# A routing table built on chip, experts in fixed order, and a down product in split passes

## The chip, the core and the metric

The kernel runs on one core of a Trainium2 chip. The core has TensorE (PE, matrix products into PSUM), VectorE (DVE), ScalarE (ACT), GpSimd (POOL) and SyncE (SP), which here issues nearly all DMA transfers. The metric is the device time of one execution in microseconds. TensorE's clock is 2.4 GHz, or 1.2 GHz where the profile's granted clock reads 0.5.

## What is computed

One decoder block on 2048 tokens of width 1024, all in float32. A token-mixing half (dilated attention beside a state-space layer, merged by gates) is followed by a mixture of experts:

```python
h = rms_norm(x, g_pre_ffn) * (1.0 + sc2) + sh2
g_sel = top_k(hf @ w_rg + b_rg, 1)                   # one of 4 groups
top_v, top_i = top_k(e_in, 2)                        # two of its 8 experts
weights = g_gate * softmax(top_v)
# rows of each expert padded to whole blocks of MOE_BLOCK = 128
row_tok = zeros((cap,)).at[dest].set(tok_flat[order])
xb = hf[row_tok].reshape(n_blocks, 128, d)
yb = (silu(xblk @ w1[e]) * (xblk @ w3[e])) @ w2[e]   # for each block, its expert e
out = zeros((n_tok, d)).at[row_tok].add(yb * row_w[:, None])
x = x + gt2 * rms_norm(out, g_post_ffn)
```

There are 32 experts, w1 and w3 are 1024 x 512 and w2 is 512 x 1024, so each matrix of an expert is 2 MB. The 4096 assignments of these inputs need 49 blocks.

## The kernel before

The program runs in stages with a barrier of all engines between them: modulation, projection, state-space layer, attention, merge (`stage_merge`), routing (`stage_route`), experts (`stage_experts`), output (`stage_output`). Inside a stage each engine has its own instruction list, in the order in which the code writes it, and engines meet at semaphores. Each engine's wait holds back all that is written behind it; SP's waits hold back the loads behind them.

*Split products.* TensorE has a reduced float32 type (`FR`). Where the kernel wants full precision from it, a matrix is split: ScalarE copies it into a hi part of that type, VectorE subtracts to get the lo part, and TensorE sums hi*hi, lo*hi and hi*lo. w1 and w3 are treated so, in four pieces of 128x2048 an expert (`split_hi` on ScalarE, line 2117; `split_lo` on VectorE, line 2153). The down product with w2 is a plain float32 product, which the trace lists as two records each (line 2045).

*Merge.* Sixteen tiles of 128 tokens, with a software pipeline: in step s the branches of tile s, the output projection of tile s-1 and the router of tile s-2. The merged tile is written to a buffer of its own (`mg`, line 1647). VectorE writes the normalised row without the affine (`xn`, line 1635); ScalarE applies scale and shift when it takes the transposed tile out of PSUM for the router, eight instructions with a column each (line 1551). `xn` is stored as `s_xn`.

*Routing.* VectorE finds the experts by comparisons, TensorE sums one-hot rows to ranks, and VectorE works out each token's row (`dest`). 32 indirect DMAs of GpSimd scatter token numbers into DRAM (line 1734), and SP reads the table back as `rowtok` (line 1744). VectorE also writes a small table `blk` by which the engines of the next stage steer: which side of the weight buffers a block uses, on which counts of the semaphores it waits, and which expert is r-th in the order (`R_EXPERT`), over the experts that have rows.

*Experts.* For block n TensorE makes the 48 products of w1 and w3 with the gathered rows (`ps_g`, `ps_u`, line 2063), turns the rows of block n+1 (`ps_xT`, line 2029), makes the down product of block n-1 (`ps_y`, line 2045) and turns the activations of block n (`ps_aT`, line 2074). ScalarE and VectorE turn the gathered rows into `xgT_exact` with the affine, then into hi and lo; in the first block of an expert they then split w1 and w3 of the next expert. ScalarE stores the results of block n-1. On SP:

```python
sp.wait_ge(u_mm, start)      # the expert before the last has left its side
... load w1, w3 of rank r to side b
sp.wait_ge(y_mm, start)
... load w2 of rank r to side b
```

Everything is double: w1 and w3 in hi and lo, w2, the gathered rows `xg` and the results `yo`. The rows of `s_yb` that belong to no block (7 pairs here) are filled with zeros by SP behind the first two experts' loads (line 1992).

Of the kernel before, what the change touches and what calls it, by code (L numbers as in the profile page):

```python
# [39 lines left out]
SIDE, OTHER, JOB, N_SPLIT, W2_A, W2_B, NEXT_A, NEXT_B, R_EXPERT, R_START, META = range(11)  # L40
PIECES = 4

# [419 lines left out]
def stage_modulation(nc, g, A, S):  # L462
# [3 lines left out]
    with Ctx(nc) as c:  # L466
# [14 lines left out]
        gcol = c.sb("gcol", [P, 2, KD])  # L481
        xs = c.sb("xs", [P, D])
# [23 lines left out]
        with nc.Block() as block:  # L506
            @block.sync
            def _(sp):
# [34 lines left out]
                bias["wait"](sp)  # L543

# [70 lines left out]
            def _(v):  # L615
# [19 lines left out]
                for j in range(4):  # L635
                    v.wait_ge(rows_done, j + 1)
                    v.tensor_copy(g["grow"][:, j // 2, (j % 2) * 512:(j % 2 + 1) * 512], psw[:, 0, :]).then_inc(rows_out, 1)
# [648 lines left out]
def stage_merge(nc, g, A, S):  # L1286
# [5 lines left out]
    with Ctx(nc) as c:  # L1292
# [13 lines left out]
        mg = c.sb("mg", [P, D])  # L1306
# [30 lines left out]
        lg_d = c.sem("logits_done")  # L1337
        x1_st, xn_st = ([c.sem(f"{n}{b}") for b in range(2)] for n in ("x1_st", "xn2_st"))
# [23 lines left out]
        with nc.Block() as block:  # L1362
            @block.sync
            def _(sp):
# [12 lines left out]
                load_oyg(0, 0)  # L1377
                weights(wG[:, :, :], "w_glu", G_in)
# [17 lines left out]
                def body(s, i, b):  # L1396
# [22 lines left out]
            def _(pe):  # L1419
# [14 lines left out]
                def loaded(s, t, sem, n):  # L1434

                    if isinstance(s, int) and t == 0:
                        pe.wait_ge(sem, n)

                def body(s, i, b):
# [33 lines left out]
                    if real(s - 1):  # L1473
                        pe.wait_ge(m_d, s)
                        turn(0, mg[:, 0:512], m_tp)
                        turn(1, mg[:, 512:1024], m_tp)
# [12 lines left out]
                    if real(s - 1):  # L1489
                        pe.wait_ge(m_T, 2 * s)  # L1490
                        if past(s, 2):
                            pe.wait_ge(x1_d, s - 1)
                        loaded(s, s - 1, wo_lo, KD)
# [10 lines left out]
            def _(act):  # L1504
# [13 lines left out]
                def body(s, i, b):  # L1518
# [25 lines left out]
                    if real(t):  # L1544
                        for h in range(2):
# [24 lines left out]
            def _(v):  # L1570
# [46 lines left out]
                def residual(t, i, b):  # L1617
# [6 lines left out]
                    if past(t, 2):  # L1624
                        v.wait_ge(x1_st[b], 16 * i)
                    v.wait_ge(x_in[b], 16 * i + 16)
                    did(v.scalar_tensor_tensor(out=x1[b][:, :], in0=psW[:, :, :].rearrange("p a n -> p (a n)"),
                                               scalar=st["rstd"][:, 0:1], in1=g["grow"][:, 0, :], op0=ALU.mult, op1=ALU.mult),
# [6 lines left out]
                    v.tensor_scalar(xn[b][:, :], x1[b][:, :], st["rstd2"][:, 0:1], None, ALU.mult).then_inc(xn_d, 1)  # L1635

                def merge(t, i, b):
# [3 lines left out]
                    if past(t, 1):  # L1641
                        v.wait_ge(m_tp, 2 * t)
# [4 lines left out]
                    v.tensor_tensor(mg[:, :], gt[b][:, 0, :], gt[b][:, 1, :], ALU.add).then_inc(m_d, 1)  # L1647
# [24 lines left out]

                combine(0, 0, 0)
# [3 lines left out]
def stage_route(nc, g, A, S):  # L1677
# [3 lines left out]
    with Ctx(nc) as c:  # L1681
        def sb(name, shape, dt=F32):
            return c.sb("r_" + name, shape, dt)

        lg = g["logits"]
        w8, w8i = sb("w8", [P, EPG]), sb("w8i", [P, EPG], I32)
        bi, bf = sb("bi", [P, NBLK], I32), sb("bf", [P, NBLK])
        tok = sb("tok", [P, NT], I32)
        tri, one = sb("tri", [P, P]), sb("one", [P, P])
        gm, gs, gate = (sb(n, [P, NT]) for n in ("gm", "gs", "gate"))  # L1690
# [6 lines left out]
        OH = [sb(f"OH{k}", [P, NT, NGR, EPG]) for k in range(2)]  # L1697
        oh = sb("OHs", [P, NT, NE])
        tot = sb("tot", [P, NT, NE])
        pre = sb("pre", [P, NT + 1, NE])  # L1700
        rank = sb("rank", [P, NT, NE])
        nb, cum, st0 = (sb(n, [P, NE]) for n in ("nb", "cum", "st0"))
        cmp_ = sb("cmp", [P, NBLK, NE])
        be, nr, rn, par = (sb(n, [P, NBLK]) for n in ("be", "nr", "rn", "par"))
        hf, hu, e1 = (sb(n, [P, NBLK]) for n in ("hf", "hu", "e1"))
        cr = sb("cr", [P, NE, NBLK])
        npf, np2, nrk = (sb(n, [P, 1]) for n in ("npf", "np2", "nrk"))
        dest_f = sb("dest_f", [P, NT])
        zi = sb("zi", [P, NBLK + 1], I32)
        ps = [c.ps(f"ps_rank{n}", [P, 512]) for n in range(2)]  # L1710
        io, tri0 = c.sem("r_iota"), c.sem("r_tri0")
        st_, ex, exd, mm = c.sem("r_step"), c.sem("r_exp_in"), c.sem("r_exp"), c.sem("rank_mm")
        ohd, z_st, sc, ready, tb = c.sem("r_oh"), c.sem("r_zero_st"), c.sem("r_scatter"), c.sem("r_dest"), c.sem("r_table")
        zd = c.sem("r_zero")
        rows = S["row_tok"]

        with nc.Block() as block:
            @block.gpsimd
            def _(pool):
                nc.gpsimd.iota(w8i[:, :], [[-1, EPG]], base=EPG, channel_multiplier=0).then_inc(io, 1)  # L1720
                nc.gpsimd.iota(bi[:, :], [[1, NBLK]], base=0, channel_multiplier=0).then_inc(io, 1)
                nc.gpsimd.iota(tok[:, :], [[P, NT]], base=0, channel_multiplier=1).then_inc(io, 1)
                nc.gpsimd.memset(one[:, :], 1.0).then_inc(io, 1)
                nc.gpsimd.memset(tri[:, :], 1.0).then_inc(tri0, 1)
                pool.wait_ge(tri0, 1)
# [3 lines left out]
                pool.wait_ge(io, 5)  # L1729
                pool.wait_ge(z_st, 16)  # L1730
# [624 lines left out]
```

## Time and profile before

| | us |
|---|---|
| timed runs, median of 3 | 3755.09 (3748.82 to 3768.80) |
| profiled execution, its own time | 3778.58 |
| its span in the trace | 3776.9 |
| TensorE busy | 3054.9 (81%) |
| VectorE busy | 1564.2 (41%) |
| ScalarE busy | 1143.0 (30%) |
| bytes moved by DMA | 589.77 MB, mean 156 GB/s |

Busy times are sums over the span and say nothing of who waits for whom; the rows in the section below show single stretches. Matrix products are pipelined, so the start of one to the start of the next is its price, not its listed duration.

### The profile page before, as it was taken

To read this page: it belongs to the slowest core of one execution; us is meant where nothing else is said; L and a number is where in the kernel's file an instruction comes from. 1 tells how busy PE (TensorE), PEld (TensorE's weight loads), DVE (VectorE), ACT (ScalarE), POOL (GpSimd) and SP (SyncE) were. 2 spreads that over 40 slices of the span, in tenths; PEclk is the share of its full clock that TensorE was granted. 3 is DMA by queue.
4 is the path that set the end of the run, shared out by engine and by line. 5 is a ranking of instruction groups with operands and counts; after the bars stand their busy time and mean duration, and the time that the engine had idled before them with its cause. 6 is when DMAs were issued, how large, how long until landed. Compare 5 with 4: busy or idle time off the path is not lost. (4 is left out here: it accounts for less than half of the span.)

```text
span 3776.9 us, 45665 instructions
## 1 busy us (share of the span) xinstructions
PE 3054.9 (81%) x13436; PEld 2093.3 (55%) x13437; DVE 1564.2 (41%) x3299; ACT 1143.0 (30%) x2241; POOL 355.6 (9%) x455
## 2 busy tenths in 40 slices
PE   4575999899967888886888888804989999998860
PEld 0124888688856555553555555503656666665540
DVE  6814222311114555544544444253454433545536
ACT  1122000211111566542322232203344333434433
POOL 4300111011100000000000000030000000000014
PEclk8787999999988888857889998856999999999985
DMA  6856112411257333335222222039586455767848
GB/s 188 250 200 206 67 70 79 140 67 67 76 189 263 99 95 101 107 93 188 101 79 92 87 95 78 28 12 328 199 304 220 172 183 189 267 231 292 303 150 290
DMA packets 260533, 589.77 MB, mean 156 GB/s; under 512 B 56643, under 2 KB 95555, under 8 KB 253548
## 3 DMA queue, kind: packets, MB, share of 16 engines
q1 hardware_dynamic: 231836, 499.83, 39.2%
q0 software_dynamic: 16816, 56.52, 4.3%
q10 hardware_dynamic: 11808, 32.51, 2.2%
q8 instruction: 38, 0.62, 0.1%
q14 instruction: 35, 0.29, 0.0%
HBM read 459.34 MB, written 142.57 MB: 159 GB/s over the span
## 5 line engine op out<-in xcount | busy, mean ns | idle before, releaser
L783 PE MATMUL pso<-w_in_hi,h_hi 128*128 128x512 f32 x1024 | 405.0, 395 | 20.6 <-issue 14.6
L783 PE MATMUL pso<-w_in_lo,h_hi 128*128 128x512 f32 x1024 | 401.2, 392 | 0.0
L783 PE MATMUL pso<-w_in_hi,h_lo 128*128 128x512 f32 x1024 | 401.1, 392 | 0.0
L2045 PE MATMUL ps_y<-w_sb,actT 128*128 x800 | 357.2, 600 | 8.5 <-DVE actT L2169 8.5
L2153 DVE TENSOR_TENSOR w_lo<-w_lo,w_hi (+1 forms) x128 | 284.7, 2286 | 103.3 <-ACT w_hi L2117 103.3
L2117 ACT ACTIVATE w_hi<-w_lo (+1 forms) x128 | 233.9, 1898 | 172.9 <-DMA w_lo<-in_w_dram 172.9
L2045 PEld LDWEIGHTS ps_y<-w_sb,actT 128*128 128x128 f32 x800 | 149.9, 192 | 180.4 <-issue 180.4
L2063 PE MATMUL ps_g<-w_hi,xgT_hi 128*128 x400 | 171.3, 428 | 83.4 <-DVE w_lo L2153 83.4
L783 PEld LDWEIGHTS pso<-w_in_hi,h_hi 128*128 128x128 f32 x1024 | 194.0, 189 | 63.5 <-issue 17.3
L1106 ACT ACTIVATE probs<-probs,negmax 128x256 f32<-128x256 f32 (+1 forms) x384 | 173.2, 453 | 160.7 <-DVE negmax L1065 160.0
L783 PEld LDWEIGHTS pso<-w_in_lo,h_hi 128*128 128x128 f32 x1024 | 193.7, 189 | 40.9
L783 PEld LDWEIGHTS pso<-w_in_hi,h_lo 128*128 128x128 f32 x1024 | 194.1, 190 | 39.2
L2161 DVE TENSOR_TENSOR act<-act,ps_u 128x512 f32<-128x512 f32 x50 | 34.4, 688 | 345.5 <-PE ps_u L2063 340.5
L826 DVE TENSOR_SCALAR h_exact<-pst,acol,bcol 128x128 f32<-128x128 f32 x256 | 84.5, 402 | 220.3 <-PE pst L776 219.8
L590 PE MATMUL ps_mod_row<-wmod,scol 128*1 128x512 f32 x192 | 104.7, 687 | 85.5 <-DMA wmod<-in_w_mod_dram 85.5
L2063 PE MATMUL ps_g<-w_hi,xgT_lo 128*128 x400 | 165.6, 414 | 0.0
L2063 PE MATMUL ps_g<-w_lo,xgT_hi 128*128 x400 | 164.8, 412 | 0.0
L2063 PE MATMUL ps_u<-w_hi,xgT_hi 128*128 x400 | 158.6, 396 | 0.0
L2063 PE MATMUL ps_u<-w_lo,xgT_hi 128*128 x400 | 158.5, 396 | 0.0
L2063 PE MATMUL ps_u<-w_hi,xgT_lo 128*128 x400 | 158.5, 396 | 0.0
L759 POOL TENSOR_TENSOR h_lo<-h_exact,h_hi 128x1024 fp32r<-128x1024 f32 x32 | 76.6, 2392 | 835.7 <-ACT h_hi L729 835.7
L1430 PE MATMUL psBS<-w_branch_s,sT 128*128 128x512 f32 x256 | 145.4, 732 | 11.0 <-ACT sT L1509 11.0
(352 smaller groups left out, 5134.7 us busy)
## 6 DMA issues: line engine op xcount, KB each, us to landing
w_lo<-in_w_dram SPq DMA_DIRECT2D x64, 2048.0 KB, 15.1
w_sb<-in_w_dram SPq DMA_DIRECT2D x32, 2048.0 KB, 8.5
s_yb<-yo ACTq DMA_DIRECT2D x50, 512.0 KB, 6.3
wmod<-in_w_mod_dram SPq DMA_DIRECT2D x48, 512.0 KB, 5.5
qk<-s_qkvu SPq DMA_DIRECT2D x48, 512.0 KB, 3.8
rec<-s_rec SPq DMA_DIRECT2D x32, 704.0 KB, 4.2
xt<-in_x_dram SPq DMA_DIRECT2D x32, 512.0 KB, 5.3
w_raw<-in_w_in_dram SPq DMA_DIRECT2D x32, 512.0 KB, 5.5
```

Of the source, the lines that this page charges most:

```text
L590: mm = nc.tensor.matmul(psw[0:1, h, :], scol[:, k:k + 1], wm[j % NWB][:, 512 * h:512 * h + 512], start=k == 0, stop=k == KD - 1)
L759: nc.gpsimd.tensor_tensor(hl[b][:, :, :], h[:, :, :], hh[b][:, :, :], ALU.subtract).then_inc(lo_d, 1)
L783: mm = nc.tensor.matmul(pso[n][:, :], a[b][:, k, :], w[:, k, cols], start=k == 0 and m == 0, stop=k == KD - 1 and m == 2)
L826: v.tensor_scalar(h[:, k, :], pst[k // 4][:, k % 4, :], g["acol"][:, 0, k:k + 1], g["bcol"][:, 0, k:k + 1], ALU.mult, ALU.add).then_inc(ht, 1)
L1106: e = nc.scalar.activation(pr[m % 4][:, h, k0:], pr[m % 4][:, h, k0:], ACT.Exp, bias=nm[m % 4][:, h:h + 1], accum_out=osb[r][:, AW + NH + ...
L1430: mm = nc.tensor.matmul(o_[:, h, 0:n], xT_[:, k, :], w_[:, k, 512 * h:512 * h + n], start=k == 0, stop=k == w_.shape[1] - 1)
L2045: mm = nc.tensor.matmul(psY[:, h, :], aT[:, k, :], w2[:, ds(side, 1), k, 512 * h:512 * h + 512].rearrange("p a n -> p (a n)"), start=k == ...
L2063: mm = nc.tensor.matmul(o[:, :], xp[:, k, :], wp[:, ds(side, 1), m, k, :].rearrange("p a n -> p (a n)"), start=k == 0 and q == 0, stop=k = ...
L2117: nc.scalar.activation(piece(hi13, side, j), piece(lo13, side, j).bitcast(F32), ACT.Copy).then_inc(hi_d, 1)
L2153: v.tensor_tensor(piece(lo13, side, j), piece(lo13, side, j).bitcast(F32), piece(hi13, side, j), ALU.subtract).then_inc(lo_d, 1)
L2161: v.tensor_tensor(ac[:, :], ac[:, :], psU[:, :], ALU.mult).then_inc(ac_d, 1)
```

## The change

Five things, all in one edit.

1. The table `rowtok` no longer goes through DRAM. For each of the 32 columns of `dest`, VectorE writes a 128x128 matrix that holds the token's number at its row within the block (`at_row`) and TensorE multiplies it with a one-hot over blocks (`in_blk`); the 32 products add up to the table. Ranks come from a running sum on VectorE and two products.
2. Experts go in the order 0 to 31, each with at least one block. w1 and w3 of experts 0 and 1 are loaded by SP during the routing stage, and expert 0's are split there; the first gather is issued there too.
3. w2 has one raw buffer (`w2r`) instead of two sides, and is split in two pieces into `w2h` and `w2l` in the first block of its expert. The activations are split too, and the down product takes three passes.
4. The affine of the expert rows moves into the merge: VectorE multiplies by a row `arow` and adds a row `brow`, both built from the columns ahead of the merge; ScalarE then only copies for the router. The gate rows `grow` leave the shared buffers: they are stored to DRAM in the modulation stage and loaded in merge and output. The merged tile is written over the gates.
5. `xg` and `yo` become single, and the empty rows of `s_yb` are filled behind the last w2 load.

```diff
@@ modulation, SP's list
                 bias["wait"](sp)
+                sp.wait_ge(rows_out, 4)
+                sp.dma_start(S["grow"].rearrange("r p n -> p r n"), grow[:, :, :]).then_inc(grow_st, 16)
+                sp.wait_ge(grow_st, 16)
@@ merge
-                        sp.wait_ge(m_d, s + 1)
+                        sp.wait_ge(m_tp, 2 * s + 2)
                         load_oyg(s + 2, b)
...
-                            for k in range(4):
-                                kk = 4 * h + k
-                                e = nc.scalar.activation(xT[:, kk, :], psT[h][:, k, :], ACT.Identity,
-                                                         bias=g["bcol"][:, 1, kk:kk + 1], scale=g["acol"][:, 1, kk:kk + 1])
-                            e.then_inc(x_T, 1)
+                            nc.scalar.activation(xT[:, 4 * h:4 * h + 4, :], psT[h][:, :, :], ACT.Copy).then_inc(x_T, 1)
...
-                    v.tensor_scalar(xn[b][:, :], x1[b][:, :], st["rstd2"][:, 0:1], None, ALU.mult).then_inc(xn_d, 1)
+                    did(v.scalar_tensor_tensor(out=xn[b][:, :], in0=x1[b][:, :], scalar=st["rstd2"][:, 0:1], in1=arow[:, :],
+                                               op0=ALU.mult, op1=ALU.mult), xs_d, t + 1)
+                    v.tensor_tensor(xn[b][:, :], xn[b][:, :], brow[:, :], ALU.add).then_inc(xn_d, 1)
@@ routing
-                for k in range(2):
-                    for t in range(NT):
-                        pool.indirect_dma_start(rows, bass.IndirectOffsetOnAxis(g["dest"][:, k, t:t + 1], 0),
-                                                tok[:, t:t + 1], None).then_inc(sc, 16)
+                pool.wait_ge(rowd, 1)
+                gather_rows(nc, pool, g, S, E, 0, 0)
...
+                for b in range(2):
+                    for m in range(2):
+                        load_w13(sp, A, E, b, b, m)
...
+                for j in range(2 * NT):
+                    pe.wait_ge(atd, j + 1)
+                    nc.tensor.matmul(ps_r[:, :], at_row[:, j % NA, :], in_blk[:, j // NT, j % NT, :],
+                                     start=j == 0, stop=j == 2 * NT - 1).then_inc(row_mm, 1)
...
+                    v.tensor_scalar(at_row[:, j % NA, :], iq[:, :], doff[:, k, t:t + 1], tok[:, t:t + 1],
+                                    ALU.is_equal, ALU.mult).then_inc(atd, 1)
@@ experts
+                def rank(r, b):
+                    sp.wait_ge(w2l_d, W2_PIECES * r)
+                    load_w2(r)
+                    start = entry(sp, R_START, r, 1, NBLK)
+                    for m, used in enumerate((g_mm, u_mm)):
+                        sp.wait_ge(used, start)
+                        load_w13(sp, A, E, r + 1, b, m)
+
+                load_w2(0)
+                with sp.Fori(0, NE // 2 - 1) as i:
+                    rank(2 * i + 1, 0)
+                    rank(2 * i + 2, 1)
+                sp.wait_ge(w2l_d, W2_PIECES * (NE - 1))
+                load_w2(NE - 1)
...
+                sp.wait_ge(u_mm, entry(sp, R_START, NE - 1, 1, NBLK))
+                for m, name in enumerate(("w1", "w3")):
+                    sp.dma_start(lo13[:, 0, m, 0, :].bitcast(F32), A[name][0, NE - 1, 0:P, :]).then_inc(E[("w1_in", "w3_in")[m]][0], 16)
...
-                                mm = nc.tensor.matmul(psY[:, h, :], aT[:, k, :],
-                                                      w2[:, ds(side, 1), k, 512 * h:512 * h + 512].rearrange("p a n -> p (a n)"),
-                                                      start=k == 0, stop=k == KE - 1)
+                            for q, (a, w) in enumerate(((aTh, w2h), (aTl, w2h), (aTh, w2l))):
+                                mm = nc.tensor.matmul(psY[:, h, :], a[:, k, :], w[:, k, 512 * h:512 * h + 512],
+                                                      start=k == 0 and q == 0, stop=k == KE - 1 and q == 2)
...
                     with act.If(job > 0):
-                        act.wait_ge(w13_in[0], next_a)
-                        act.wait_ge(w13_in[1], next_b)
-                        split_hi(other)
+                        for m in ("w1_in", "w3_in"):
+                            act.wait_ge(E[m][0], next_a)
+                            act.wait_ge(E[m][1], next_b)
+                        split_hi(nc, E, other)
+                        if past(n, 1):
+                            act.wait_ge(y_mm, n)
+                        act.wait_ge(w2_in, w2_n)
+                        split_w2()
...
                     with v.If(job > 0):
-                        split_lo(other, n_hi + PIECES - 1)
-                    v.wait_ge(a_tp, n + 1)
-                    if past(n, 1):
-                        v.wait_ge(y_mm, n)
-                    v.tensor_copy(aT[:, :, :], psA[:, :, :]).then_inc(a_T, 1)
+                        split_lo(v, E, other, n_hi + PIECES - 1)
+                        split_w2_lo(n_w2)
+                    v.wait_ge(ah_d, n + 1)
+                    v.tensor_tensor(aTl[:, :, :], psA[:, :, :], aTh[:, :, :], ALU.subtract).then_inc(a_T, 1)
```

The order of SP's list in the loop over experts, one expert of the loop body, before. A semaphore is printed under the name of its first user in the program: `e_st3` is `u_mm`, `E_done` is `y_mm`. An ISA row is the wait or the register work ahead of the DMA; TENSOR_LOAD reads the table `blk`.

```order
L1944 TENSOR_LOAD blk
L1944 ISA x2
L1979 ISA [waits e_st3]
L1979 DMA w13_lo<-in_w1_dram 128x8x512
L1979 DMA w13_lo<-in_w3_dram 128x8x512
L1983 DMA w2_sb<-in_w2_dram 128x4x1024 [waits E_done]
```

The same list after. Here `e_st0` is `w2l_d`, `s12_done` is `g_mm` and `E_step` is `u_mm`.

```order
L2027 DMA w2_raw<-in_w2_dram 128x4x1024 [waits e_st0]
L1999 ISA
L1999 TENSOR_LOAD blk
L1999 ISA x2
L1732 ISA [waits s12_done]
L1732 DMA w13_lo<-in_w1_dram 128x8x512
L1732 DMA w13_lo<-in_w3_dram 128x8x512 [waits E_step]
```

The load of w2 moved ahead of those of w1 and w3, and waits for VectorE's split of w2 instead of for TensorE's product.

VectorE's list in the first block of an expert, the end of the block's body, before (`trig_done` is `hi_d`, `E_done` is `y_mm`, `zer_st` is `a_tp`).

```order
L2153 TENSOR_TENSOR w13_lo<-w13_lo,w13_hi 128x2048
L2152 REGISTER_ALU
L2153 ISA [waits trig_done]
L2153 TENSOR_TENSOR w13_lo<-w13_lo,w13_hi 128x2048
L2164 UNCONDITIONAL_BRANCH
L2169 COPY actT<-ps_aT 128x512 [waits E_done,zer_st]
```

The same place after (`k_psum` is `hi_d`, `e_out` is `w2h_d`, `zer_done` is `ah_d`).

```order
L1726 ISA [waits k_psum]
L1726 TENSOR_TENSOR w13_lo<-w13_lo,w13_hi 128x2048
L2188 TENSOR_TENSOR w2_lo<-w2_raw,w2_hi 128x2048 [waits e_out]
L2187 REGISTER_ALU
L2188 TENSOR_TENSOR w2_lo<-w2_raw,w2_hi 128x2048 [waits e_out]
L2198 UNCONDITIONAL_BRANCH
L2202 TENSOR_TENSOR actT_lo<-ps_aT,actT_hi 128x512 [waits zer_done]
```

Two subtractions of w2 pieces now stand between the last piece of the next expert's w1 and w3 and the activations that the block's own down product needs.

## Rows read from the trace of the kernel before

**Rows 1.** Stretches: bounds, length, busy time of each engine, granted clock, DMA share, GB/s.

```profile
1744.00:2470.90 726.90, 614.80 (x2112) 381.45 (x2112) 308.88 (x488) 190.72 (x374) 0.04 (x1) 0.87 0.26 95
2470.90:2587.70 116.80, 5.72 (x12) 2.74 (x12) 49.76 (x127) 12.23 (x13) 40.47 (x48) 0.51 0.56 100
2587.70:3652.20 1064.50, 998.35 (x3800) 680.85 (x3800) 477.53 (x477) 429.69 (x474) 68.28 (x144) 0.96 0.65 235
```

**Rows 2.** Timeline, TensorE in a steady block: start, length (us), line, operation, idle before.

```profile
3010.45 1.04 PE L2029 MATMUL ps_xT<-ident,xg 128*128 128x128 f32 x8
3011.32 7.03 PE L2045 MATMUL ps_y<-w_sb,actT 128*128 x16
3018.19 0.60 PE L2074 MATMUL ps_aT<-ident,act 128*128 128x128 f32 x4
3018.86 0.40 PE L2063 MATMUL ps_g<-w_hi,xgT_lo 128*128 x1
3019.10 0.39 PE L2063 MATMUL ps_g<-w_lo,xgT_hi 128*128 x1
...
3029.86 1.03 PE L2029 MATMUL ps_xT<-ident,xg 128*128 128x128 f32 x8
```

**Rows 3.** Timeline, TensorE in one of the eight blocks that wait for weights.

```profile
3480.18 0.60 PE L2074 MATMUL ps_aT<-ident,act 128*128 128x128 f32 x4
3487.64 0.79 PE L2063 MATMUL ps_g<-w_hi,xgT_hi 128*128 x1 [6.87 <-DVE w_lo L2153]
...
3501.16 1.03 PE L2029 MATMUL ps_xT<-ident,xg 128*128 128x128 f32 x8
```

**Rows 4.** Timeline, SP: the loads of w2 and of w1, w3.

```profile
3509.10 0.37 SPq L1983 DMA_DIRECT2D w_sb<-in_w_dram  x1
3511.23 2.33 SPq L1979 DMA_DIRECT2D w_lo<-in_w_dram  x2
```

**Rows 5.** Timeline, ScalarE: the first copies of the weights of that load.

```profile
3531.12 7.31 ACT L2117 ACTIVATE w_hi<-w_lo  x4 [6.95 <-DMA w_lo<-in_w_dram]
```

**Rows 6.** Timeline, VectorE: the same four pieces.

```profile
3533.19 8.89 DVE L2153 TENSOR_TENSOR w_lo<-w_lo,w_hi  x4 [7.76 <-ACT w_hi L2117]
```

**Rows 7.** Stretch in which that load ran, columns as in rows 1.

```profile
3519.00:3531.00 12.00, 9.93 (x36) 5.45 (x34) 3.28 (x6) 2.56 (x5) 1.35 (x3) 1.00 1.05 386
```

**Rows 8.** Timeline, SP: the stores of empty rows.

```profile
2581.45 34.65 SPq L1992 DMA_DIRECT2D s_yb<-zero_rows  x14
```

**Rows 9.** Timeline, VectorE, ScalarE, TensorE: end of the tables and first products.

```profile
2522.64 0.14 DVE L1902 CAST blk<-r_nrk 1x1 int32<-1x1 f32 x1
2574.21 7.31 ACT L2117 ACTIVATE w_hi<-w_lo 128x2048 fp32r<-128x2048 f32 x4 [92.53 <-DMA w_lo<-in_w_dram]
2587.73 0.79 PE L2063 MATMUL ps_g<-w_hi,xgT_hi 128*128 x1 [25.84 <-DVE w_lo L2153]
```

**Rows 10.** Timeline, TensorE: the router's eight products (two records each) at 1.2 GHz.

```profile
2434.92 3.63 PE L1470 MATMUL psBS<-w_router,x2T 128*128 128x36 f32 x16 [2.15 <-ACT x2T L1551]
```

**Rows 11.** Timeline, merge: TensorE's router products, then copies on ScalarE and VectorE.

```profile
1838.71 2.07 PE L1470 MATMUL psBS<-w_router,x2T 128*128 128x36 f32 x16 [2.56 <-ACT x2T L1551]
...
2056.09 1.98 PE L1470 MATMUL psBS<-w_router,x2T 128*128 128x36 f32 x16 [2.56 <-ACT x2T L1551]
2095.55 2.83 PE L1470 MATMUL psBS<-w_router,x2T 128*128 128x36 f32 x16 [2.56 <-ACT x2T L1551]
...
2397.43 1.98 PE L1470 MATMUL psBS<-w_router,x2T 128*128 128x36 f32 x16 [2.56 <-ACT x2T L1551]
...
2439.48 0.60 ACT L1509 ACTIVATE mT_hi<-psT 128x512 fp32r<-128x512 f32 x1 [4.62 <-PE psT L1423]
...
2456.29 1.28 DVE L1627 SCALAR_TENSOR_TENSOR x<-psW,st_rstd,grow 128x1024 f32<-128x1024 f32 x1
...
2460.67 0.75 DVE L1635 TENSOR_SCALAR xn<-x,st_rstd 128x1024 f32<-128x1024 f32 x1
```

**Rows 12.** The page, DMA issues: count, KB each, median us to landing.

```profile
s_qkvu<-proj_st SPq DMA_DIRECT2D x16, 1024.0 KB, 4.7
```

More of the change, by code:

```diff
@@ L1714, in stage_route @@
-        zd = c.sem("r_zero")
-        rows = S["row_tok"]
+        OH = sb("OH", [P, 2, NGR, EPG, NT])
+        oh, upto, before = (sb(n, [P, NE, NT]) for n in ("oh", "upto", "before"))
+        rank = sb("rank", [P, NE, NT])
+        nb, first, st0 = (sb(n, [P, NE]) for n in ("nb", "first", "st0"))
+        cum = sb("cum", [P, P])
+        cum_c = sb("cum_c", [P, 1])
+        ended = sb("ended", [P, NBLK])
+        be, hf = sb("be", [P, NBLK]), sb("hf", [P, NBLK])
+        tab = sb("tab", [P, META + 1, NBLK])
@@ L1815, in _ @@
-                v.engine_nop().then_inc(ohd, 1)
-                tt(dv[:, :], v12[1][:, :], v12[0][:, :], ALU.subtract)
-                v.engine_nop().then_inc(ex, 1)
+                both = [OH[:, k, :, :, :].rearrange("p a b t -> p (a b) t") for k in range(2)]
+                v.tensor_tensor(oh[:, :, :], both[0], both[1], ALU.add).then_inc(ohd, 1)
+                v.wait_ge(ohd, 1)
+                did(v.tensor_tensor_scan(flat(upto[:, :, :]), flat(keep[:, :, :]), flat(oh[:, :, :]), 0.0, ALU.mult, ALU.add))
@@ new lines, in _ @@
+                v.tensor_tensor_scan(cum[:, 0:NE], one[:, 0:NE], nb[:, :], 0.0, ALU.mult, ALU.add).then_inc(cumd, 1)
+                v.wait_ge(cumd, 1)
+                tt(first[:, :], cum[:, 0:NE], nb[:, :], ALU.subtract)
+                ts(st0[:, :], first[:, :], float(P), None, ALU.mult)
+                v.wait_ge(rank_mm, 1)
+                tt(rank[:, :, :], ps[:, :, :], st0[:, :].unsqueeze(2).to_broadcast([P, NE, NT]), ALU.add)
+                v.wait_ge(cum_mm, 1)
+                did(v.tensor_copy(cum_c[:, :], ps_c[:, :]))
@@ new lines, in _ @@
+                v.tensor_scalar(ended[:, :], iq[:, 0:NBLK], cum_c[:, 0:1], None, ALU.is_ge).then_inc(endd, 1)
+                for k in range(2):
+                    tt(both[k], both[k], rank[:, :, :], ALU.mult)
+                    did(v.tensor_reduce(dest_f[:, k, :], both[k].rearrange("p e t -> p t e"), AX_X, ALU.add))
+                floor(dblk[:, :, :], dest_f[:, :, :], 1.0 / P, -0.5 + 0.5 / P)
+                did(v.scalar_tensor_tensor(out=doff[:, :, :], in0=dblk[:, :, :], scalar=-float(P), in1=dest_f[:, :, :],
+                                           op0=ALU.mult, op1=ALU.add))
@@ new lines, in _ @@
+                did(v.scalar_tensor_tensor(out=tab[:, NEXT_A, :], in0=tab[:, SIDE, :], scalar=16.0, in1=tab[:, NEXT_B, :],
+                                           op0=ALU.mult, op1=ALU.add))
+                did(v.tensor_copy(tab[:, R_START, 0:NE], first[:, :]))
+                floor(tab[:, META, 0:1], cum[:, NE - 1:NE], 0.5, 0.25)
+                for n, (k, off) in enumerate(((2.0, -1.0), (1.0, -1.0), (-1.0, NBLK / 2))):
+                    ts(tab[:, META, n + 1:n + 2], tab[:, META, 0:1], k, off, ALU.mult, ALU.add)
@@ L1896, in _ @@
-                for n, (k, off) in enumerate(((2.0, -1.0), (1.0, -1.0))):
-                    ts(np2[:, :], npf[:, :], k, off, ALU.mult, ALU.add)
-                    did(v.tensor_copy(blk[0:1, META, 3 + n:4 + n], np2[0:1, :]))
-                ts(npf[:, :], npf[:, :], -1.0, NBLK / 2, ALU.mult, ALU.add)
-                did(v.tensor_copy(blk[0:1, META, 1:2], npf[0:1, :]))
-                floor(nrk[:, :], nrk[:, :], 0.5, 0.25)
-                did(v.tensor_copy(blk[0:1, META, 2:3], nrk[0:1, :]))
```

442 lines of the change are left out of this document (211 added, 231 removed).

## The prediction

> **What bounds the kernel now.** I read the stretches first [rows 1]. Of the 3776.9 us of the profiled execution, the merge takes 726.9 us, the routing table and the start of the experts 116.8 us, and the experts, from their first product to their last, 1064.5 us. The change leaves the product work of the 1740 us ahead of the merge alone, and the output stage does the same sums. So three stretches decide.
>
> In the expert stretch TensorE paces. A block of 128 rows runs from one turn of the gathered rows to the next in 19.41 us without a gap [rows 2]: 48 split products at a pitch of 0.234 us (11.2 us), eight transposes, the down product's 16 passes in 6.87 us (3011.32 to 3018.19), four transposes. Fifty blocks are 971 us. The other 93 us are in few places: eight times a block waits some 6.9 us for its split weights and then runs its first products at 1.2 GHz, so that it lasts 9.3 us longer (3480.18 to 3501.16 is 20.98 us where 11.67, as 3018.19 to 3029.86, is usual) [rows 3]; four smaller stalls and the cold start make up the rest. Those eight waits are a load that came late: SP issued w2 at 3509.10 and w1, w3 of the following expert at 3511.23 [rows 4], ScalarE could begin to split them at 3531.12 [rows 5], VectorE at 3533.19 [rows 6]. One load of all three matrices took 22.0 us, longer than a block. The kernel lives with that because SP loads one expert ahead of need, on two sides for each matrix. Which experts hurt follows from the routing: counted with the reference's formulas on these inputs, 20 experts have one block, 7 have two, 5 have three, and a 50th block pads the last pair.
>
> **Part by part.** *Down product.* 16 passes of 6.87 us become 24 split products at 0.234 us, 5.6 us: a block needs 18.2 us. If TensorE went on pacing, that would be 50 x 1.25 = 63 us less. The Trainium skill (FP8 and Floating Point Precision, TensorE Precision Notes) says true FP32 makes four passes and a split in three would by that cost three quarters, 5.15 us. The rows say 5.6, as the pitch of a split product is 0.234 and not 0.215; by the page the gain would be 86 us instead of 63.
>
> *Who feeds it.* This is where I see the price. Before, w2 lay on two sides and was multiplied as it came. Now there is one raw w2, which must be split into w2_hi and w2_lo before the next w2 may come in, and SP waits for that split (w2l_d) at the head of its loop. Behind it in the same queue stand the loads of w1 and w3 of the next expert. On VectorE the split of w2 stands behind the split of that next expert's w1 and w3, as on ScalarE. So there is a ring: w1, w3 of expert r+1 land; they are split; w2 of r is split; only then SP issues w2 of r+1 and w1, w3 of r+2. Nothing of it overlaps, and TensorE does not appear in it. Its length from rows: landing to first piece on VectorE 2.1 us (3531.12 to 3533.19), four pieces 8.9 [rows 6], two pieces of w2 of the same size 4.4, semaphore and issue 0.3, then the load. That took 22.0 us with one store of results and one gather in it; the store now falls ahead of it, so I take 21.3. The ring is 37.0 us. Bounds: the bytes alone (6.29 MB at the 386 GB/s of [rows 7]) and 1.9 us of start, 18.2, give 33.9; 22.6 for the load, with the store in it, gives 38.3. An expert of one block needs 18.2 us of TensorE and one of two blocks 36.4, so the ring sets both. After an expert of three blocks TensorE's 54.5 us set it, since that expert's side comes free only with its last block.
>
> The sum for the experts: first product to the first w2 split 30.7 us (a cold block 13.5 as in [rows 3], 1.8 to the rows' copies, 15.4 of splits); 25 rings of 37.0 are 925; five of 54.5 are 272.5. The last ring is longer: SP now stores the empty blocks (14 stores, 7.3 MB) behind the last w2 and ahead of two small dummy loads, and ScalarE waits for these in the last expert's first block. The 14 stores held SP for 34.65 us before, against weights still in the queue [rows 8]; by bytes at 386 GB/s they are 19 us, and I take 25. With w2 (7.5) and the dummies (2) that is 34.5, and 15.4 of splits: 50. The tail (down product at half clock, transposes, copies, last down product) is 16.5. Together 1294.7 against 1064.5: **+230 us**.
>
> *The buffers that become one* (xg, yo) cost nothing as long as a gather and a store end within a block: a gather is now issued behind the turn of its predecessor, some 17 us ahead of its use, and the longer blocks widen that cover. Without it each would add its landing time to every block. The affine on the gathered rows is gone from both engines, worth nothing where they wait for a load.
>
> *Route and start.* Before, the tables end at 2522.64, SP reads the row table back behind 32 scatters, ScalarE gets its first weights at 2574.21 and the first product starts at 2587.73 [rows 9]. After, weights are asked for at 2471 and land under the tables. One-hots as before, to about 2482 (1.4 us more of POOL's constants, two conversions less); ranks, counts, two reductions to 2492; comparing with the blocks 2.3 us; then 32 small products. The nearest row is the router's, eight in 3.63 us at 1.2 GHz, 0.45 us each [rows 10]: 14.4 to 16 us, to 2510 (with TensorE at 2.4 GHz VectorE's 0.27 us an instruction would set it: 2503). Tables of blocks 5.3 us, gate weights 1.3, first lo split 8.9: 2526; barrier 1.4; turn, copies: first product near 2532.3. That is **-55 us** (-62 to -47).
>
> *Merge.* Thirteen steps take 42.98 us each (1838.71 to 2397.43); the shortest is 39.46 (2056.09 to 2095.55) [rows 11]. In each TensorE waits 2.56 us for ScalarE's eight copies with scale and shift ahead of the router. Two copies of 0.60 us (as mT_hi's) replace them: the wait falls to 0.85, 1.7 us less. VectorE pays for it: two whole passes (1.28, and a little less) where one of 0.75 stood, 1.8 us more [rows 11]. They delay the gating of the branch, which was ready 3 us ahead of its use, so they fit, barely. The loads of o, y and the gates for step s+2 now wait until TensorE has turned the merged tile: some 25 us later in the step. The attention's combination is then about 3 us late, under a cover of 20 us; were that gone, 3 us a step, 40 in all. What is unsure is the clock: steps above 39.5 us ran partly at 1.2 GHz after that wait. If it stays high the gain is 5.3 us a step; if nothing changes, 1.7. I take 2.5 for 14 steps: **-35** (-73 to -20). The last two steps lose what they gain.
>
> *Stores and loads of the gate rows.* A 1 MB store with its wait ends the modulation: 4.7 us, as a 1 MB store took [rows 12]. Two 0.5 MB loads at 386 GB/s: 1.4 each. **+7.5**. The row products ahead of the merge lie under TensorE's wait for its first tile.
>
> Sum: 230 - 55 - 35 + 7.5 = **+147 us**, on the profiled execution's 3778.6 us (1.7 beyond its span): 3926. That execution was 0.6% above the median of the timed runs, 3755.1, to which the same sum gives **3902 us**.
>
> **The rivals.** *Faster, chance 0.04:* the ring does not bind, because SP's loads start early enough or two matrices' splits overlap the next load; TensorE paces with 18.2 us: 908 + 17 = 925 us, 140 less than now, and 3755 - 140 - 55 - 35 + 7 = 3532. For it: TensorE is busy 998 of the 1064.5 us [rows 1]. Against it: the order of SP's rows and the eight stalls that a milder form of it makes already. It decides where load and splits together fall below 18 us a block; they are 37. *No difference, 0.02:* a ring of 31 us would cancel the gains; 33.9 is the floor. *A slower load, 0.1:* memory gives less than in the rows. At 1.5 us more for each of 25 rings: +38, 3940. The Trainium skill (DMA: Bandwidth & Descriptors, Specifications) has a limit of about 358 GB/s for HBM per core, which for 6.29 MB gives that 1.5 us; the row at 386 speaks against it on this core. *The merge keeps the high clock, 0.14:* 38 more off, 3864. *The forecast, 0.7.*
>
> **How the numbers follow.** The ring's bounds are 25 x (-3.1 to +1.3) = -78 to +33, the merge's -38 to +15, the start's -7 to +8. Not all lie on one side: 3835 to 3950. Measured differences below about 0.5% count as none here. Faster 0.04, within 0.5% 0.02, slower 0.94.
>
> **What would show it.** In SP's row each w2 load stands about 0.3 us behind the end of a w2_lo split, 37 us apart where experts are single; TensorE idle 16 to 19 us ahead of the first ps_g product of nearly each expert, waiting for w_lo, and of ps_y in the first block of those with three blocks; mean granted clock below 0.96. The down product's pitch 0.234; first ps_g product about 61 us after the merge's end; the wait for x2T below 1 us. Gaps near 7 us would mean that the ring is broken somewhere, and the forecast with it.

## The result, and the profile after

The changed kernel takes **3881.3 us** (median; 3861.7 to 3887.3) against 3760.3 us before, a ratio of 1.031 (95% interval 1.027 to 1.034). Its profiled execution spans 3883.0 us, 106.1 more than that of before. The forecast was 3902 (3835 to 3950). In medians the change costs 121 us, in the profiled executions 106, as that of before lay 18 us above its own median and that of after 3; what follows is between the profiled executions.

The stretches of the changed kernel, with the columns of [rows 1], between TensorE's records: first to last router product, on to the first expert product, on to the last copy of a result, and the output:

```profile
1842.08:2401.43 559.35, 492.61 (x1896) 313.08 (x1896) 284.71 (x430) 139.76 (x243) 0.00 (x0) 0.97 0.27 93
2401.43:2467.15 65.72, 25.08 (x98) 21.22 (x99) 46.22 (x119) 10.15 (x9) 4.94 (x17) 0.50 0.42 150
2467.15:3756.20 1289.05, 954.99 (x4200) 773.18 (x4200) 554.77 (x392) 509.71 (x443) 67.13 (x148) 0.87 0.54 195
3756.20:3883.00 126.80, 0.00 (x0) 0.00 (x0) 76.31 (x96) 41.31 (x65) 60.66 (x97) 0.51 0.77 273
```

In the kernel before, the merge between the same two records was

```profile
1838.71:2465.59 626.88, 541.30 (x1896) 340.94 (x1896) 257.59 (x413) 166.53 (x333) 0.00 (x0) 0.88 0.21 77
```

Merge: 67.5 us less, at a granted clock of 0.97 instead of 0.88. From the last router product to the first expert product it was 122.1 us (2465.59 to 2587.73) and is 65.7: 56.4 less. Experts: their last result now leaves PSUM from 3755.20 on, 1288.1 us behind the first product, and from 3652.31 on before, 1064.6 behind it: 223.5 more. The rest: 3.4 us ahead of the first router product, 3.2 behind the experts. 223.5 - 67.5 - 56.4 + 3.4 + 3.2 is the 106.1, up to rounding.

One turn of an expert with one block, which answers to [rows 4 to 7], in timeline rows of SP, ScalarE, VectorE and TensorE:

```profile
3536.24 4.49 DVE L2188 TENSOR_TENSOR w_lo<-w_raw,w_hi 128x2048 fp32r<-128x2048 f32 x2
3540.91 0.37 SPq L2027 DMA_DIRECT2D w_raw<-in_w_dram  x1
3542.15 3.20 SPq L1732 DMA_DIRECT2D w_lo<-in_w_dram  x2
3561.43 7.31 ACT L1720 ACTIVATE w_hi<-w_lo  x4 [16.73 <-DMA w_lo<-in_w_dram]
3563.50 8.90 DVE L1726 TENSOR_TENSOR w_lo<-w_lo,w_hi  x4 [17.97 <-ACT w_hi L1720]
3566.04 0.79 PE L2105 MATMUL ps_g<-w_hi,xgT_hi 128*128 x1 [16.11 <-DVE w_lo L1726]
3572.32 4.48 DVE L2188 TENSOR_TENSOR w_lo<-w_raw,w_hi 128x2048 fp32r<-128x2048 f32 x2
3576.83 0.37 SPq L2027 DMA_DIRECT2D w_raw<-in_w_dram  x1
```

The split of w2 ends at 3540.73, SP issues the next w2 0.2 us later, the load takes until 3561.43, both splits follow, and 35.9 us after its predecessor the next w2 is issued. Two stretches of this turn, one inside the load and one inside the splits:

```profile
3544.00:3560.00 16.00, 5.93 (x29) 4.67 (x27) 1.29 (x2) 0.70 (x2) 1.35 (x3) 0.82 1.02 390
3562.00:3577.00 15.00, 10.96 (x37) 8.77 (x38) 13.50 (x7) 11.86 (x8) 0.00 (x0) 0.69 0.09 35
```

The DMA engines move 390 GB/s and then next to nothing; VectorE is nearly idle and then busy 13.5 of 15 us. Of the 31 intervals between w2 issues, 26 have a mean of 36.6 us, and five, of experts with three blocks, take 53.1 to 55.2.

Places in the merge, the routing stage, a down product and the last expert, in timeline rows:

```profile
2108.86 1.98 PE L1488 MATMUL psBS<-w_router,x2T 128*128 128x36 f32 x16 [0.74 <-ACT x2T L1568]
2114.06 7.13 PE L1440 MATMUL psBS<-w_branch_s,sT 128*128 128x512 f32 x16 [0.69 <-ACT sT L1528]
2146.49 1.98 PE L1488 MATMUL psBS<-w_router,x2T 128*128 128x36 f32 x16 [0.74 <-ACT x2T L1568]
...
2431.58 13.89 PE L1840 MATMUL ps_rows<-r_in_blk,r_at_row 128*128 128x64 f32 x64 [6.27 <-DVE r_at_row L1930]
2467.15 0.79 PE L2105 MATMUL ps_g<-w_hi,xgT_hi 128*128 x1 [1.51 <-DVE xgT_lo L2183]
...
3065.34 0.39 PE L2088 MATMUL ps_y<-w_hi,actT_lo 128*128 128x512 f32 x1
...
3067.19 0.39 PE L2088 MATMUL ps_y<-w_hi,actT_hi 128*128 128x512 f32 x1
...
3685.18 0.38 SPq L2027 DMA_DIRECT2D w_raw<-in_w_dram  x1
3685.93 27.25 SPq L2049 DMA_DIRECT2D s_yb<-zero_rows  x14
3714.65 1.63 SPq L2053 DMA_DIRECT2D w_lo<-in_w_dram  x2
3720.25 7.31 ACT L1720 ACTIVATE w_hi<-w_lo  x4 [30.09 <-DMA w_lo<-in_w_dram]
3736.27 0.80 PE L2088 MATMUL ps_y<-w_hi,actT_hi 128*128 128x512 f32 x1 [28.78 <-DVE actT_lo L2202]
```

The merge's step is 37.6 us where [rows 11] has 39.5 at best and 43 in the mean. The 32 small products take 13.89 us. In the last expert TensorE waits 28.8 us, since the dummy loads stand behind 27.25 us of stores; from the last load of w2 (3685.18) to the down product behind that wait (3736.27) it is 51.1 us.

### The profile page after: what moved, and what is told of

It is laid out like the page before. It is cut to its first block and busy times, and to the rows that moved or that the text cites. A ratio compares the mean times of both kernels' runs of the same rounds, so it can differ in the third digit from the quotient of the medians.

```text
span 3883.0 us, 46060 instructions
## 1 busy us (share of the span) xinstructions
PE 2984.5 (77%) x13938; PEld 2177.6 (56%) x13939; DVE 1666.0 (43%) x3224; ACT 1190.6 (31%) x2110; POOL 320.6 (8%) x427
## 5 line engine op out<-in xcount | busy, mean ns | idle before, releaser
L1726 DVE TENSOR_TENSOR w_lo<-w_lo,w_hi (+1 forms) x132 | 293.6, 2287 | 383.0 <-ACT w_hi L1720 382.9
L2088 PE MATMUL ps_y<-w_hi,actT_hi 128*128 128x512 f32 x400 | 167.4, 419 | 114.9 <-DVE actT_lo L2202 114.9
L2105 PEld LDWEIGHTS ps_g<-w_hi,xgT_hi 128*128 128x128 f32 x400 | 83.6, 209 | 242.2 <-issue 223.4
L2088 PE MATMUL ps_y<-w_lo,actT_hi 128*128 128x512 f32 x400 | 162.2, 405 | 0.0
L2088 PE MATMUL ps_y<-w_hi,actT_lo 128*128 128x512 f32 x400 | 161.6, 404 | 0.0
L735 ACT ACTIVATE h_hi<-h_exact 128x1024 fp32r<-128x1024 f32 x32 | 33.9, 1060 | 398.4 <-DVE h_exact L832 398.4
```

The lines of the kernel that those rows point to most:

```text
L735: nc.scalar.activation(hh[b][:, :, :], h[:, :, :], ACT.Copy).then_inc(hi_d, 1)
L1726: v.tensor_tensor(w13_piece(E["lo13"], side, j), w13_piece(E["lo13"], side, j).bitcast(F32), w13_piece(E["hi13"], side, j), ALU.subtract). ...
L2088: mm = nc.tensor.matmul(psY[:, h, :], a[:, k, :], w[:, k, 512 * h:512 * h + 512], start=k == 0 and q == 0, stop=k == KE - 1 and q == 2)
L2105: mm = nc.tensor.matmul(o[:, :], xp[:, k, :], wp[:, ds(side, 1), m, k, :].rearrange("p a n -> p (a n)"), start=k == 0 and q == 0, stop=k = ...
```

## The experiments

Each kernel is the changed one with the edit shown. Times are medians; ratios are to runs of the kernel before on the same chip. Its medians there lie between 3760.2 and 3770.4 us (3760.3 beside the changed kernel), so a difference in us from the changed kernel is good to some 10 us; only the ratios are free of that.

**SP's order turned round.**

```diff
-                    sp.wait_ge(w2l_d, W2_PIECES * r)
-                    load_w2(r)
                     start = entry(sp, R_START, r, 1, NBLK)
                     for m, used in enumerate((g_mm, u_mm)):
                         sp.wait_ge(used, start)
                         load_w13(sp, A, E, r + 1, b, m)
+                    sp.wait_ge(w2l_d, W2_PIECES * r)
+                    load_w2(r)
```

> Only SP's loop is reordered: w1 and w3 of expert r+1 are asked for as soon as TensorE is done with expert r-1, and the wait for the split of w2, with the load of w2 of expert r, comes behind them. Work and bytes are unchanged. Theory (a ring through SP's wait: load, split of w1 and w3, split of w2, next load, 36.6 us for each expert): the loads run under the splits, an expert of one block takes 18.2 to 20.5 us (TensorE's 18.2, or 7.3 MB at 386 GB/s, 18.9), the experts fall from 1285 us to 1000 to 1040, the whole to 3600 to 3660. Rival (the added bytes in flight and VectorE's added splitting are the cost, whatever the order): an expert of one block stays over 30 us and the whole over 3800.

3552.2 us, ratio 0.941 (0.938 to 0.943). With the same instructions and bytes the kernel takes 329 us less than the changed one. Timeline rows of SP, then of TensorE's turns beside them:

```profile
3200.93 0.37 SPq L2027 DMA_DIRECT2D w_raw<-in_w_dram  x1
3202.20 3.29 SPq L1732 DMA_DIRECT2D w_lo<-in_w_dram  x2
3218.94 0.37 SPq L2027 DMA_DIRECT2D w_raw<-in_w_dram  x1
...
3183.77 1.03 PE L2071 MATMUL ps_xT<-ident,xg 128*128 128x128 f32 x8
3201.82 1.03 PE L2071 MATMUL ps_xT<-ident,xg 128*128 128x128 f32 x8
3219.86 1.03 PE L2071 MATMUL ps_xT<-ident,xg 128*128 128x128 f32 x8
```

A block takes 18.05 us, and TensorE sets it. The rival, that bytes and VectorE's work are the cost in any order, is out. The time fell below the range given, 3600 to 3660: from the first product to the last copy of a result the experts take 961.8 us (2462.53 to 3424.36) and not 1000 to 1040, as most blocks stay at 18.0 to 18.1 us and only a few reach 18.5 to 20.6.

**The down product alone undone** (w2 on two sides, fp32, loaded one expert ahead; the stores of empty rows go back ahead of SP's loop with it; the core of the edit):

```diff
-                            for q, (a, w) in enumerate(((aTh, w2h), (aTl, w2h), (aTh, w2l))):
-                                mm = nc.tensor.matmul(psY[:, h, :], a[:, k, :], w[:, k, 512 * h:512 * h + 512],
-                                                      start=k == 0 and q == 0, stop=k == KE - 1 and q == 2)
+                            mm = nc.tensor.matmul(psY[:, h, :], aT[:, k, :],
+                                                  w2[:, ds(side, 1), k, 512 * h:512 * h + 512].rearrange("p a n -> p (a n)"),
+                                                  start=k == 0, stop=k == KE - 1)
```

> The down product alone is undone: w2 on two sides, loaded one expert ahead, multiplied as it comes in fp32; routing table, early weights, merge, single buffers for the gathered rows and the results stay as in the changed kernel. Theory (all of the experts' loss is the ring that the single raw w2 makes): blocks of 19.4 us again with stalls near 7 us, experts 1285 to about 1060, the whole near 3660 (3635 to 3685). Rival (the single buffers for gathered rows and results cost in each block too): blocks of 21 to 23 us, the whole 3730 to 3840.

3657.1 us, ratio 0.971 (0.969 to 0.973). The stretch of the experts, and TensorE in a block that waits and the next ones:

```profile
2461.45:3524.18 1062.73, 993.95 (x3800) 678.99 (x3800) 414.75 (x328) 363.38 (x329) 69.83 (x148) 0.97 0.66 237
...
3311.52 0.79 PE L2103 MATMUL ps_g<-w_hi,xgT_hi 128*128 x1 [7.02 <-DVE w_lo L1726]
3325.02 1.03 PE L2069 MATMUL ps_xT<-ident,xg 128*128 128x128 f32 x8
...
3344.44 1.04 PE L2069 MATMUL ps_xT<-ident,xg 128*128 128x128 f32 x8
```

1062.7 us, as before the change, with stalls of 7 us and blocks of 19.42. So the single buffers for gathered rows and results cost nothing that shows here, and the whole loss of the experts comes with the split down product, its loading and the place of the stores behind it; of the 224 us the stores' place is about 28, as the run with the dummy loads below tells.

**The splits' order turned round** on ScalarE and on VectorE (ScalarE's wait for the down product moves up with w2):

```diff
+                        if past(n, 1):
+                            act.wait_ge(y_mm, n)
+                        act.wait_ge(w2_in, w2_n)
+                        split_w2()
                         for m in ("w1_in", "w3_in"):
                             act.wait_ge(E[m][0], next_a)
                             act.wait_ge(E[m][1], next_b)
                         split_hi(nc, E, other)
...
+                        split_w2_lo(n_w2)
                         split_lo(v, E, other, n_hi + PIECES - 1)
```

> Only the order of the splits is turned round on ScalarE and VectorE: w2 of expert r first, then w1 and w3 of expert r+1; SP's order stays. Theory (ring through the end of w2's split): the next load no longer waits for the split of w1 and w3, but ScalarE now waits for the previous down product ahead of both splits, some 7.5 us into the block, so an expert of one block takes about 26 us instead of 36.6, those of two and three blocks stay; 20 experts of one block x 10 = 200 us less, the whole near 3685 (3650 to 3730). Rival (the order on the engines does not matter, as the load's 21 us and the splits' 15 add up anyway): over 3850.

3781.1 us, ratio 1.004 (1.002 to 1.007): 100 us less than the changed kernel, where 200 were expected. Rows of ScalarE and TensorE:

```profile
3515.33 3.71 ACT L2146 ACTIVATE w_hi<-w_raw 128x2048 fp32r<-128x2048 f32 x2 [4.82 <-PE ps_y L2088]
3518.94 7.29 ACT L1720 ACTIVATE w_hi<-w_lo  x4
...
3524.21 0.79 PE L2105 MATMUL ps_g<-w_hi,xgT_hi 128*128 x1 [8.48 <-DVE w_lo L1726]
...
2872.93 0.80 PE L2088 MATMUL ps_y<-w_hi,actT_hi 128*128 128x512 f32 x1 [3.39 <-DVE actT_lo L2202]
```

The ring is shorter, but a new chain takes its place: down product, split of w2, split of w1 and w3, first product. TensorE waits 8.5 us in it and starts at half clock, so an expert of one block takes 28.1 to 29.7 us and not 26; experts of two and three blocks, which I had left alone, take 4 to 5 us more in the mean (41.2 to 42.6, and 57.8 to 59.5). The copy of aT stood behind both splits already, but now both begin only when the previous down product is done, and TensorE waits 3.4 us for actT_lo.

**The dummy loads ahead of the stores of empty rows.**

```diff
+                sp.wait_ge(u_mm, entry(sp, R_START, NE - 1, 1, NBLK))
+                for m, name in enumerate(("w1", "w3")):
+                    sp.dma_start(lo13[:, 0, m, 0, :].bitcast(F32), A[name][0, NE - 1, 0:P, :]).then_inc(E[("w1_in", "w3_in")[m]][0], 16)
                 sp.wait_ge(zero_d, 1)
                 with sp.If(n_pairs < NBLK // 2):
```

> Only the end of SP's program: the two small dummy loads stand ahead of the 14 stores of empty rows, not behind them. Theory (ScalarE waits in the last expert for the dummies, which stand behind 27 us of stores): the last ring falls from 51.1 us to 37 or less, 14 us off, the whole near 3867 (0.4% below the changed kernel), unless the stores then delay the last results or w2. Rival (the last w2 and its split set that ring anyway, or the stores' traffic moves to the end and costs the same there): within 4 us of the changed kernel.

3853.5 us (ratio 1.022, 1.019 to 1.025), 28 less than the changed kernel, twice what was expected. In rows of SP and TensorE:

```profile
3675.84 0.38 SPq L2027 DMA_DIRECT2D w_raw<-in_w_dram  x1
3676.84 0.92 SPq L2047 DMA_DIRECT2D w_lo<-in_w_dram  x2
3678.14 28.48 SPq L2052 DMA_DIRECT2D s_yb<-zero_rows  x14
...
3701.43 0.80 PE L2088 MATMUL ps_y<-w_hi,actT_hi 128*128 128x512 f32 x1 [4.28 <-DVE actT_lo L2202]
```

From the last w2 to the last but one down product it is 25.6 us, and was 51.1. I had taken a whole ring as the floor, but this one loads no w1 and w3.

**Both orders of SP.** The two edits to SP together.

> Both orders of SP together: w1 and w3 of the following expert ahead of the wait for w2's split, and the two dummy loads ahead of the 14 stores of empty rows. Theory (TensorE paces the experts, and TensorE's 31.8 us of waiting in the last expert is for the dummies behind the stores): that wait all but goes, 25 to 29 us less than the first order alone (3552), the whole near 3526. Rival (with faster blocks the stores now collide with the last w2, or hold back the last results): 3540 to 3552.

**3521.9 us, ratio 0.935 (0.931 to 0.938)**: faster than both kernels, 359 us below the changed one. The experts' stretch, the wait in the last expert with the first order alone, and what is left of it with both:

```profile
2455.07:3391.49 936.42, 913.30 (x4200) 743.86 (x4200) 554.27 (x392) 508.81 (x443) 66.22 (x148) 0.99 0.74 269
...
3405.61 0.80 PE L2088 MATMUL ps_y<-w_hi,actT_hi 128*128 128x512 f32 x1 [31.79 <-DVE actT_lo L2202]
...
3371.99 0.80 PE L2088 MATMUL ps_y<-w_hi,actT_hi 128*128 128x512 f32 x1 [7.69 <-DVE actT_lo L2202]
```

936.4 us with a mean clock of 0.99, and TensorE busy 913 of them. The 31.8 us of waiting have become 7.7.

**The same, with the copies of the affine rows behind the first tile's combination.**

```diff
+                combine(0, 0, 0)
                 for r, dst in enumerate((arow, brow)):
...
                 v.wait_ge(row_d, 2)
-                combine(0, 0, 0)
```

> The same as with both orders of SP, and on VectorE the two copies of the affine rows stand behind the first tile's attention combination instead of ahead of it. Theory (these copies held back the first transposition of attn by 3.3 us after TensorE's row products, 1758.88 against 1755.5): the first branch product starts 2 to 3.4 us earlier, the whole 3 us less, which only the trace can tell. Rival (the load of o for the first tile is what is awaited): no change at that place.

3530.9 us, ratio 0.937 (0.933 to 0.940), with the interval overlapping that of both orders. Its four times (3528.2 to 3534.8) all lie above the four of both orders on the same chip (3519.8 to 3525.9), and in the traces the work ahead of the place, which is the same, ends 13.5 us later; no gain in the whole can be read. At the place itself: from the attention's last transposition to the first product with w_branch_a it is 30.6 us (1738.14 to 1768.76) and 32.6 with the rows first (1724.60 to 1757.19), 2.0 us less and at the lower end of what was expected. At the first router product 1.3 us of it are left (106.9 against 108.2). TensorE's second row product now waits 7.63 us for VectorE.

**Router's copies, two variants.** First, eight plain copies:

```diff
-                            nc.scalar.activation(xT[:, 4 * h:4 * h + 4, :], psT[h][:, :, :], ACT.Copy).then_inc(x_T, 1)
+                            for k in range(4):
+                                e = nc.scalar.activation(xT[:, 4 * h + k, :], psT[h][:, k, :], ACT.Copy)
+                            e.then_inc(x_T, 1)
```

> The changed kernel, but each transposed half leaves PSUM for the router by four copies of 128 columns instead of one of 512: ScalarE's eight copies as before the change, only without scale and shift. The sums are the same. TensorE's wait for x2T goes back from 0.74 to 2.2 to 2.6 us a step. Theory A (that wait is what lets the clock fall in the merge): steps of 41 to 43 us with stretches at 1.2 GHz, 50 to 75 us more in all, 3930 to 3955. Theory B (the wait costs its own length and the clock falls for another reason, such as the traffic): steps of 39.3, 25 to 28 us more, near 3908.

3901.5 us (ratio 1.036, 1.032 to 1.040). The premise failed: the wait rose to 1.12 us only. Second, `ACT.Identity` with `bias=c01[:, 0:1], scale=c01[:, 1:2]` (zeros and ones) in the same loop:

> The changed kernel, and in the merge the transposed rows leave PSUM by eight copies with a scale and a shift as before the change, by columns of ones and zeros, so that the sums stay the same. (Plain copies of 128 columns turned out short: the wait for x2T was 1.12 us, not 2.56.) Theory A (the wait of 2.56 us ahead of the router product is what lets the clock fall): steps of 41.6 to 44.8 us as before the change instead of 37.5, 14 steps, 60 to 80 us more, 3940 to 3960. Theory B (the wait costs its length alone): steps of 39.4, 25 us more, near 3906.

3941.9 us (ratio 1.049, 1.046 to 1.052), 61 more than the changed kernel. TensorE's and ScalarE's rows, first of the first variant and then of the second, and the merge of each in one stretch:

```profile
2067.95 1.98 PE L1488 MATMUL psBS<-w_router,x2T 128*128 128x36 f32 x16 [1.12 <-ACT x2T L1569]
2144.59 1.47 ACT L1569 ACTIVATE x2T<-psT 128x128 f32<-128x128 f32 x8 [0.49 <-PE psT L1433]
...
2046.08 1.97 PE L1489 MATMUL psBS<-w_router,x2T 128*128 128x36 f32 x16 [2.56 <-ACT x2T L1570]
2084.26 2.90 ACT L1570 ACTIVATE x2T<-psT,c 128x128 f32<-128x128 f32 x8 [0.49 <-PE psT L1434]
2092.87 8.99 PE L1441 MATMUL psBS<-w_branch_s,sT 128*128 128x512 f32 x16 [0.69 <-ACT sT L1529]
```

```profile
1834.34:2408.48 574.14, 502.14 (x1896) 316.94 (x1896) 284.62 (x430) 145.57 (x333) 0.00 (x0) 0.95 0.26 90
1834.46:2459.80 625.34, 535.68 (x1896) 336.78 (x1896) 286.00 (x430) 167.70 (x333) 0.00 (x0) 0.89 0.24 83
```

With waits of 0.74, 1.12 and 2.56 us a step the merge takes 559.4, 574.1 and 625.3 us. The last is what the merge took before (626.9). Against the first the wait's own length explains 15 x 0.38 = 5.7 of 14.7 us and 15 x 1.82 = 27.3 of 66 us; the rest goes with the clock (0.97, 0.95 and 0.89 in the stretch), as in the sixteen branch products, 8.99 us here and 7.13 in the changed kernel's row. Theory A holds, and the later loads and VectorE's longer passes have next to no share in the gain: with them, and with the old wait, the merge is within 1.6 us of before.

**Early weights undone:** `sp.wait_ge(rowd, 1)` ahead of the routing stage's four loads.

> The changed kernel, but the first loads of w1 and w3 wait in the routing stage until the row table is done (2446), as they stood behind the tables before the change. Theory (the table's shorter chain gives most of the 55 us, early weights only what the splits then wait): weights land 11 to 12 us after 2446, the splits end 9 us later than now, the first expert product comes 8 to 12 us later, the whole near 3890. Rival (the early weights give most of it): 25 to 40 us later, over 3905.

3882.6 us, ratio 1.031 (1.027 to 1.036), which does not differ from the changed kernel. Rows of its SP and ScalarE:

```profile
2427.35 12.25 SPq L1732 DMA_DIRECT2D w_lo<-in_w_dram  x4
...
2443.11 7.31 ACT L1720 ACTIVATE w_hi<-w_lo 128x2048 fp32r<-128x2048 f32 x4 [40.37 <-DMA w_lo<-in_w_dram]
```

From the last router product to the first expert product it is 77.1 us (2383.13 to 2460.22) instead of 65.7. Of the 56.4 us gained, 11.4 hang on the early weights, while 45 remain without them. In the whole they don't show: 11 us are 0.3%, less than the interval's width, and in this execution the work ahead of the merge, which does not differ, was 16 us shorter (first router product at 1826.09 and 1842.08).

**Half of w3 left out** of each load in the loop.

```diff
+                            sp.dma_start(E["lo13"][:, b, m, 0:KD // 2, :].bitcast(F32), src[:, 0:KD // 2, :]).then_inc(E["w3_in"][b], 16)
```

> The changed kernel, but half of w3 is left out of each load in the experts' loop (1.05 of 6.29 MB; the results are then not the reference's). Theory (every byte of the load lies in the ring): the ring is 2.7 us shorter (1.05 MB at 386 GB/s), 33.9 instead of 36.6 in 25 rings, some 65 us less, the whole near 3815; only down to 36.1 where an expert has two blocks (TensorE's own time), so 45 to 65 less. Rival (the load's start and its descriptors, not bytes, set it, or the load overlaps other work): under 20 us less.

3815.1 us (ratio 1.014, 1.012 to 1.017), 66 less. SP's rows:

```profile
3519.81 0.37 SPq L2027 DMA_DIRECT2D w_raw<-in_w_dram  x1
...
3553.29 0.37 SPq L2027 DMA_DIRECT2D w_raw<-in_w_dram  x1
```

33.5 us from issue to issue where 35.9 to 36.1 stood with the whole load: with 1.05 MB less the ring is 2.5 us shorter, and at 386 GB/s these bytes are 2.7. Hardly any of their time was hidden.

## Why the prediction was right, and where it missed

**The ring: right in place and size.** Forecast 37.0 us a turn, measured 36.6 (load 20.5 instead of 21.3, issue 0.2 us behind the split); 54.5 for three blocks, measured 54.3 in the mean; last turn 50, measured 51.1; start 30.7, measured 30.7 (2467.15 to 2497.8). The stretch: 1294.7 forecast, 1288.1 measured. It is shown by undoing it in three ways: SP's order (-329), the splits' order (-100), the down product (-224, of which about 28 are the stores' place), and by its bytes (-66).

**The slower load: out.** With 390 GB/s inside the load, the limit of about 358 GB/s for HBM per core that the Trainium skill states (DMA: Bandwidth & Descriptors, Specifications) does not bind here; the measurement decides. In the rival's sum 6.29 MB at 358 GB/s are 1.3 us more than at 386, and not 1.5.

**The split's own gain: right but unseen.** The down product's pitch is 0.23 us (eight pitches in 3065.34 to 3067.19), and TensorE's block 18.05 us against the forecast 18.2. (What the prediction calls 16 passes are the 16 records of eight fp32 products.) The change could not cash it; with SP's order mended it shows. The rival in which TensorE paces had 925 us for the experts; the mended kernel takes 936.

**Route and start: right.** -55 forecast, -56.4 measured.

**Merge: the step that failed is the term "I take 2.5 for 14 steps: -35".** Measured -67.5 over 15 steps, 4.5 each; over the thirteen steps of the prediction it is 5.1 each (42.98 to 37.84), where it had 5.3 for a clock that stays high. The rival "the merge keeps the high clock" (0.14, 3864) is what happened. I had taken little more than the wait's length (1.7) and left the clock for chance, though [rows 11] showed that the steps above 39.5 us ran partly at 1.2 GHz behind that wait. What the merge's term missed is 32 of the 41 us between the forecast 147 and the measured 106 on the profiled executions; the experts' 6.5 and two terms of about 1 are the others.

**Stores, loads and the row products:** 7.5 forecast and 6.6 measured, which agree by luck. The row products do not lie wholly under TensorE's wait: from the attention's last transposition to the first router product it was 106.1 us (1732.58 to 1838.71) and is 109.3 (1732.78 to 1842.08), 3.2 of the 3.4. The store that ends the modulation can't be read, as that transposition stands only 0.2 us later while such moments drift by 13.5 us. Behind the experts it is 127.8 us and was 124.6, but the runs with the same output stage lie between 124.3 and 128.4, so these 3.2 us can't be laid to the load of the gate row.

The signs named ahead stood in the trace, but for one: w2's load behind the split, TensorE's waits of 15.2 to 17.6 us ahead of the first product `ps_g` and of 15.5 to 16.8 us ahead of `ps_y` in the five experts of three blocks, a clock of 0.87 in the stretch, the first expert product some 62 us after the merge's end, and a wait of 0.74 us for x2T. The waits ahead of `ps_g` were named for nearly each expert and come 13 times: behind an expert of two or three blocks TensorE's own time all but fills the ring.

## What to carry to other kernels

Before a buffer is made single, write down the cycle of who waits for whom, with every instruction that is queued behind the wait: a load that stands behind a wait for another buffer's release inherits that wait. Where the engines and the DMA take turns in the rows, try the order of two statements first; here it was worth 8.5% of the whole and turned a loss into a gain. And a short wait of TensorE that recurs ahead of half-clock work should be priced with the clock it costs, not by its length.

## What the runs showed that I had not expected

Lengthening one wait a step from 0.74 to 1.12 us already put four of the merge's 15 steps at 40.1 to 41.0 us, where ten others stayed near 37.9 (the last is shorter, 32.8); at 2.56 us twelve of 15 were above 41. On ScalarE eight copies of 128x128 out of PSUM took 1.47 us as `ACT.Copy` and 2.90 as `ACT.Identity` with scale and shift as columns, even of ones and zeros; function and columns were changed together, so which of them costs is not shown. And the work ahead of the merge, which no edit touched, ended 13.5 us apart in two profiled executions (the attention's last transposition at 1724.60 and 1738.14), so that effects of this size had to be read between two records of one trace.
